# The attention branch of a hybrid block, turned, normalised and mixed one head later, with its PV halves added on GpSimd

## The chip, the cores and the metric

One core of a Trainium2 chip runs the program. The metric is device time in microseconds (us); the kernel is timed in whole executions, and one further execution is recorded by the hardware profiler. PE is the matrix engine (TensorE), DVE is VectorE, ACT is ScalarE, POOL is GpSimd, SP is SyncE, whose queue starts the transfers. Every engine runs its own instructions in the order in which they are written, and waits on semaphores for the others.

## The reference

All arrays are float32, the sequence has 1024 rows and the model 1024 columns. Cut to what matters here:

```python
h = rmsnorm(x, norm_gain)
a_u, a_v, a_z, b_q, b_k, b_v, b_z, i_q, i_k, i_w = split_cols(h @ w_in, IN_SIZES)
ya = spatial_gating(a_u, a_v, ...)                  # first branch, 512 columns
q, k = rmsnorm(b_q), rmsnorm(b_k)                   # 8 query heads of 64, one key head
yb = sparse_attention(q, k, b_v, i_q, i_k, i_w)     # top 256 keys of each row, bias by
                                                    # distance, softmax, times v
mixed = concat([rmsnorm(ya) * silu(a_z), rmsnorm(yb) * silu(b_z)])
out = x + mixed @ w_out
```

## The kernel before, in words

The sequence is cut into 8 tiles of 128 rows, t = 0 to 7. A float32 product is made of three matmuls: each factor is split into a high part of type fp32r (`xT_hi`, `w_hi`, made by ACT) and the rest (`xT_lo`, `w_lo`, made by DVE as a difference).

The first half of the program projects x by the columns of `w_in` and selects the keys. The second half is the attention stage, which this change is about. It runs over 64 heads m = 8t + h, with a loop of the same shape written out on PE, ACT and DVE, so that "head h of tile t" names a stretch on each of them. Tile t looks at the keys of tiles 0 to t only, so the work of a head grows with t.

For one head PE does, in this order: a number of *steps* (three matmuls of 128x512 each), in some heads a transposition for the work around attention, in every second head `pv` (probabilities times v for the last two heads, L1207), `pT` (the head's probabilities transposed, L1192, in two groups from t = 4 on), and `scores(m+2)` (L1098, L1099). ACT copies the high parts of the transposed probabilities (`hi_pT`, L973) and takes the exponential of the next head (`exps`, L957). DVE takes the low parts (`lo_pT`, L1691) and adds the bias to the scores of two heads later while it finds their maximum (`bias_max`, L1681).

Steps are work that does not depend on the head: at first the last projections of z for the second branch (32 of them, `STEPS_BZ`, heads 0 to 10), then the output projection of the tile before (`out_steps`, L1237, 16 for a tile: eight for the first 512 columns, n = 0, and eight for the others, n = 1). Both halves use one PSUM bank, so the first step of n = 1 waits until DVE has added the first half to the residual (`add_res(t, 0)`, L1733).

The second branch leaves attention as `pv` sums in PSUM, with even and odd heads one below the other. `copy_yT` (ACT, L983) copies four heads to SBUF, `turn_y` (PE, L1220) turns them into rows by a matmul with `fold`, a 128x64 matrix that adds the upper and the lower 64 partitions, `y_rows` (DVE, L1708) divides by the softmax sum, `y_square` (ACT) and `y_sums` (DVE, L1715) give the norm, and `finish_b` (POOL, L713 to L725) multiplies by the gate and the norm. `mT` (PE, L1230) then turns both branches, `hi_mix` (ACT) and `lo_mix` (DVE, L1721) split the result, and `out_steps` of that tile can start. `Q_AT`, `MIX_AT` and `YT_AT` say in which head of the next tile the query transposition, `mT` and the two `turn_y` stand:

```python
Q_AT, MIX_AT, YT_AT = 2, 6, (5, 1)
STEPS = {7: 3, 0: 3, 1: 2, 2: 2, 3: 2, 4: 2, 5: 1, 6: 1}
```

All transpositions go through two PSUM banks (`ps_tp`) in turn, in the order of `tp_plan`: each waits until the last one but one has been read by its two readers (an ACT and a DVE instruction).

The second half of `w_out` (eight blocks, `last_w`) is split late: POOL multiplies a block by its gain (L734), ACT rounds it (`hi_w`, L778), POOL takes the difference (L742), for six of the eight. This stands on POOL behind `finish_b(0)`, which multiplies by z into `yz`; that buffer lies over an earlier one, and so waits until the z of the last tiles has been stored. DVE also has selection steps left from the first half (`late`, among them a scan, L1524), which it takes one at a time behind `bias_max` in the heads h = 0, 1, 3, 6 and 7 until they have run out in tile 4.

Of the kernel before, what the change touches and what calls it, by code (L numbers as in the profile page):

```python
# [44 lines left out]
P = 128  # L45
# [8 lines left out]
def hybrid_block(nc, x, norm_gain, w_in, sgu_norm_gain, sgu_w, sgu_b, q_norm_gain, k_norm_gain,  # L54
# [42 lines left out]
    with ctx:  # L97
# [27 lines left out]
        mixT_hi = place("mixT_hi", [P, KB, P], F32R, at=top[0] - 4 * NSTAGE * BANK)  # L125

# [58 lines left out]
        fold = place("fold", [P, DH], F32)  # L185
        nat = place("nat", [P, 2, BANK], F32)
        ysq = place("ysq", [P, B_W], F32, at=top[0] - 8 * BANK)
        yz = place("yz", [P, B_W], F32, at=top[0] - 4 * BANK)
# [5 lines left out]
        yT = place("yT", [P, 4, P], F32, at=top[0])  # L194
# [132 lines left out]
        fold_ready = sem("fold_ready")  # L327
        yT_copied = sem("yT_copied")
# [31 lines left out]
        Q_AT, MIX_AT, YT_AT = 2, 6, (5, 1)  # L360
# [17 lines left out]
        STEPS_BZ = [3] * 10 + [2]  # L378
# [7 lines left out]
        BY_POOL = 6  # L386
# [52 lines left out]
        def _(sp):  # L439
# [84 lines left out]
            def load_z(t):  # L524
                if t >= 2:
                    sp.wait_ge(y_gated, t - 1)
                sp.dma_start(z_in[t % 2], z_dram[rows(t), :].rearrange("p (k c) -> p k c", c=P)
                             ).then_inc(z_loaded[t % 2], 16)
# [57 lines left out]
        def _(pool):  # L586
# [5 lines left out]
            pool.wait_ge(ident_ready, 1)  # L592
            pool.tensor_tensor(fold[:, :], ident[:, 0:DH], ident[:, DH:P], ALU.add).then_inc(fold_ready, 1)
# [111 lines left out]
            def finish_b(t):  # L705

                pool.wait_ge(y_half, 2 * (t + 1))
                pool.wait_ge(z_loaded[t % 2], 16 * (t // 2 + 1))
                if t >= 1:
                    pool.wait_ge(mixB_done, t)  # L710
                else:
                    pool.wait_ge(z_stored[1], 16 * T // 2)
                pool.tensor_tensor(yz[:, :].rearrange("p (k c) -> p k c", c=P), yb[t % 2], z_in[t % 2],  # L713
                                   ALU.mult).then_inc(y_gated, 1)
                pool.wait_ge(y_ss, t + 1)
# [10 lines left out]
                                   yz[:, :].rearrange("p (k a d) -> p k a d", a=2, d=DH),  # L726
# [11 lines left out]
            def last_w_low(k):  # L738

                raw, _, hi, lo = w_block(KB * O2 + k)  # L740
                pool.wait_ge(w_hi_done, KB * O2 + k + 1)
                pool.tensor_tensor(lo, raw, hi.bitcast(F32), ALU.subtract).then_inc(w_lo_done, 1)  # L742

            finish_b(0)
            for k in range(BY_POOL):
                last_w(k)
            last_w_low(BY_POOL - 1)
            for t in range(1, T):
                finish_b(t)
# [3 lines left out]
        def _(act):  # L753
# [3 lines left out]
            def hi_w(n):  # L757
# [18 lines left out]
                if c == O2 and k < BY_POOL:  # L776
                    act.wait_ge(last_w_scaled, k + 1)
                    act.copy(hi, raw).then_inc(w_hi_done, 1)  # L778
                else:
                    act.activation(hi, raw, ACT.Copy, scale=gain).then_inc(w_hi_done, 1)  # L780
# [196 lines left out]
            def copy_yT(t, half):  # L977
# [3 lines left out]
                if n > 0:  # L981
                    act.wait_ge(yT_done, n)
                act.copy(yT[:, :, :], pv_bank(n).rearrange("p (h s) -> p h s", h=4)).then_inc(yT_copied, 1)  # L983

            def y_square(t):
# [3 lines left out]
                else:  # L989
                    act.wait_ge(z_stored[0], 16 * T // 2)  # L990
# [14 lines left out]
            for t in range(T):  # L1005
                for h in range(H):
                    m = head_no(t, h)
                    if m in last_units:
                        tanh_z(last_units[m])
                        w_and(BZ, last_units[m])  # L1010
# [4 lines left out]
                    if h == 0 and t > 0:  # L1015
                        copy_yT(t - 1, 1)
                    if h == 4:
                        copy_yT(t, 0)
# [3 lines left out]
                    if W_FROM <= m < W_FROM + KB:  # L1022
                        hi_w(KB * O2 + m - W_FROM)
                    if h == 2 and t > 0:
                        y_square(t - 1)
            copy_yT(T - 1, 1)
# [780 lines left out]
```

## Time and profile before

| | us |
|---|---|
| median of three runs | 586.42 (585.77 to 588.8) |
| the profiled execution, its own time | 589.77 |
| its span between first and last instruction | 587.7 |
| PE busy within the span | 558.2 |
| DVE, ACT, POOL busy | 440.3, 370.9, 180.4 |

The profiled execution stands 3.35 us above the median, and 2.07 us of its time lie outside the span. Rows of the trace have a start in us from the start of the span and a duration. PE overlaps its matmuls, so what one costs is the distance from its start to the next start, not its duration. The attention stage runs from about 317 us to the end.

### The profile page before, as it was taken

The numbers are of one execution on the slowest core, as the hardware profiler recorded it, in microseconds if no ns is written. First come the engines' busy times: TensorE is split into PE (matmuls) and PEld (weight loads), VectorE is DVE, ScalarE is ACT, GpSimd is POOL, SyncE is SP. The second block draws the span as 40 slices with busy tenths as digits, with TensorE's granted clock in tenths as the row PEclk, the third lists the DMA queues.
The fourth block names the chain that finished last, engine by engine and source line by source line (L and its number), as shares of the span: only waits on it lengthen the run. The fifth ranks groups of instructions, "written<-read, shape, count | busy, mean of one in ns | idle before, by whom it ended". The sixth has DMA issues, their size and how long they took to land.

```text
span 587.7 us, 9068 instructions
## 1 busy us (share of the span) xinstructions
PE 558.2 (95%) x3038; PEld 476.5 (81%) x3038; DVE 440.3 (75%) x1120; ACT 370.9 (63%) x711; POOL 180.4 (31%) x272
## 2 busy tenths in 40 slices
PE   8999999999999999999998985999989999999987
PEld 7997888788788888878886865877878888888876
DVE  4785878998789989998887664879777676667521
ACT  5876677669976677788884554655445565555610
POOL 2660000123289977672200007522102020202030
PEclk9999999999999999999999995999989999999999
DMA  8723100113312112222112362012201201020112
GB/s 238 248 74 89 38 18 19 37 37 108 103 42 55 37 36 55 72 55 54 55 71 90 107 194 76 18 45 64 80 28 37 73 24 53 15 72 1 45 64 71
DMA packets 39981, 39.68 MB, mean 68 GB/s; under 512 B 6144, under 2 KB 28160, under 8 KB 39936
## 3 DMA queue, kind: packets, MB, share of 16 engines
q1 hardware_dynamic: 38896, 39.11, 22.1%
q8 instruction: 24, 0.39, 0.3%
q10 hardware_dynamic: 1040, 0.00, 0.1%
q14 instruction: 21, 0.17, 0.1%
HBM read 30.72 MB, written 8.39 MB: 67 GB/s over the span
## 4 chain that ended last, share of the span: by engine, by line
PE 72%; DVE 18%; ACT 3%; issue 3%; DMA 2%; POOL 1%; DVEq 0%; SPq 0%; POOLq 0%; ACTq 0%
PE ps_proj L1071 32%; PE ps_proj L1237 12%; PE ps_proj L1207 5%; PE ps_lg L1099 5%; PE ps_lg L1098 5%; PE ps_tp L1192 4%; DVE w_lo L1377 2%; PE ps_lg L1237 2%; PE ps_tp L1220 2%; DVE cand L1469 2%; DVE xT_lo L1691 1%; PE ps_tp L1230 1%; DVE rank L1458 1%; PE ps_tp L1156 1%; DMA stage<-in_w_in_dram 1%
## 5 line engine op out<-in xcount | busy, mean ns | idle before, releaser
L1071 PE MATMUL ps_proj<-w_hi,xT_hi 128*128 128x512 f32 (+1 forms) x432 | 164.3, 380 | 2.1 <-DVE w_lo L1377 2.1
L1071 PE MATMUL ps_proj<-w_lo,xT_hi 128*128 128x512 f32 (+1 forms) x432 | 161.1, 373 | 0.0
L1071 PE MATMUL ps_proj<-w_hi,xT_lo 128*128 128x512 f32 (+1 forms) x432 | 161.0, 373 | 0.0
L919 ACT ACTIVATE ps_lg<-score,cand 128x768 f32<-128x768 f32 (+2 forms) x96 | 96.0, 1000 | 10.3 <-DVE cand L1469 10.3
L1071 PEld LDWEIGHTS ps_proj<-w_hi,xT_hi 128*128 128x128 f32 x432 | 81.4, 188 | 15.4 <-DVE w_lo L1377 3.1
L1071 PEld LDWEIGHTS ps_proj<-w_lo,xT_hi 128*128 128x128 f32 x432 | 81.4, 188 | 14.9
L1071 PEld LDWEIGHTS ps_proj<-w_hi,xT_lo 128*128 128x128 f32 x432 | 81.5, 189 | 12.3
L1691 DVE TENSOR_TENSOR xT_lo<-ps_tp,xT_hi 128x512 fp32r<-128x512 f32 (+3 forms) x96 | 50.7, 553 | 44.7 <-ACT xT_hi L973 44.6
L973 ACT CAST xT_hi<-ps_tp 128x512 fp32r<-128x512 f32 (+3 forms) x96 | 43.6, 483 | 64.1 <-PE ps_tp L1192 63.7
L713 POOL TENSOR_TENSOR yz<-hi_f,lo_f 128x512 f32<-128x512 f32 x8 | 10.3, 1289 | 160.4 <-DVE hi_f L1708 116.4
L1377 DVE SCALAR_TENSOR_TENSOR w_lo<-stage,g_in,w_hi 128x512 fp32r<-128x512 f32 x48 | 43.2, 903 | 11.4 <-ACT w_hi L780 11.1
L1192 PE MATMUL ps_tp<-ident,lo_f 128*128 128x128 f32 x288 | 44.7, 278 | 7.3 <-DVE hi_f L1708 3.4
L858 ACT ACTIVATE nat<-ps_proj,rstd_x 128x512 f32<-128x512 f32 x42 | 28.7, 684 | 35.8 <-PE ps_proj L1071 19.6
L957 ACT ACTIVATE lo_f<-lo_f,negmax 128x128 f32<-128x128 f32 (+7 forms) x64 | 50.3, 785 | 0.3
L1681 DVE CUSTOM_DVE_ANT_0 lo_f<-ps_lg,score 128x384 f32<-128x384 f32 (+5 forms) x48 | 42.5, 884 | 8.4 <-PE ps_lg L1099 8.3
L890 ACT ACTIVATE relu_sb<-ps_lg 128x384 f32<-128x384 f32 (+5 forms) x48 | 36.2, 759 | 18.5 <-PE ps_lg L1099 11.0
L1237 PE MATMUL ps_proj<-w_hi,mixT_hi 128*128 128x512 f32 x112 | 45.7, 408 | 0.9 <-DVE lo_f L1733 0.9
L1422 DVE SCALAR_TENSOR_TENSOR score<-relu_sb,idx_w,score 128x384 f32<-128x384 f32 (+5 forms) x42 | 39.9, 951 | 7.3 <-ACT relu_sb L890 4.9
L1237 PE MATMUL ps_proj<-w_hi,xT_hi 128*128 128x512 f32 x112 | 44.6, 398 | 0.0
L1237 PE MATMUL ps_proj<-w_lo,mixT_hi 128*128 128x512 f32 x112 | 44.5, 397 | 0.0
L1192 PEld LDWEIGHTS ps_tp<-ident,lo_f 128*128 128x128 f32 x288 | 33.9, 144 | 12.2 <-DVE hi_f L1708 5.6
L1098 PE MATMUL ps_lg<-k_hh,xT_hi 128*128 128x512 f32 (+3 forms) x96 | 38.3, 399 | 2.0 <-DVE xT_hi L1586 2.0
(177 smaller groups left out, 1138.7 us busy)
## 6 DMA issues: line engine op xcount, KB each, us to landing
stage<-in_w_in_dram SPq DMA_DIRECT2D x48, 256.0 KB, 2.7
x_in<-in_x_dram SPq DMA_DIRECT2D x8, 512.0 KB, 5.5
lo_f<-in_x_dram SPq DMA_DIRECT2D x7, 512.0 KB, 4.1
out_dram<-lo_f SPq DMA_DIRECT2D x7, 512.0 KB, 3.5
q_scratch<-nat SPq DMA_DIRECT2D x8, 256.0 KB, 2.0
q_in<-q_scratch SPq DMA_DIRECT2D x8, 256.0 KB, 3.6
stage<-in_w_out_dram SPq DMA_DIRECT2D x8, 256.0 KB, 2.8
z_scratch<-nat SPq DMA_DIRECT2D x8, 256.0 KB, 2.1
```

The source lines that it names most:

```text
L890: act.activation(relu_sb[:, m % 2, 0:keys(t)], ps_lg[m % 2][:, 0:keys(t)], ACT.Relu).then_inc(relu_done, 1)
L919: act.activation(ps_lg[i % 2][:, 0:keys(t)], score[:, sc_off[t]:sc_off[t] + keys(t)], ACT.Sign, bias=cand[:, t:t + 1].bitcast(F32), scale= ...
L957: act.activation(rows, rows, ACT.Exp, bias=negmax[:, t % 2, h:h + 1], scale=-1.0, accum_out=den[:, t % 2, h:h + 1]).then_inc(exp_done, 1)
L973: act.copy(probsT(xT_hi, m)[:, blocks, 0:P], ps_tp[tp_slot[("p", t, h, g)]][:, 0:P * nb].rearrange("p (b s) -> p b s", b=nb)).then_inc(pT_ ...
L1071: mm = pe.matmul(ps_proj[u % 2][:, 0:n], a[:, k, rows], b[:, k, 0:n], start=(k == 0 and i == 0), stop=(k == KB - 1 and i == 2))
L1098: pe.matmul(bank[:, a:b], stack[:, h, :], hh[:, a:b], start=True, stop=False)
L1192: mm = pe.transpose(bank[:, P * (b % 4):P * (b % 4 + 1)], probs[m % 2][:, b, :], ident[:, :])
L1237: mm = pe.matmul(out_bank(t, n), a[:, k, :], b[:, k, :], start=(k == 0 and i == 0), stop=(k == KB - 1 and i == 2))
L1377: dve.scalar_tensor_tensor(out=lo, in0=raw, scalar=gain, in1=hi.bitcast(F32), op0=ALU.mult, op1=ALU.subtract).then_inc(w_lo_done, 1)
L1422: dve.scalar_tensor_tensor(out=row, in0=r, scalar=idx_w[:, t, h:h + 1], in1=row, op0=ALU.mult, op1=ALU.add).then_inc(score_acc, 1)
L1681: dve.tensor_tensor_reduce(probs[m % 2][:, 0:t + 1, :], blocks(ps_lg[m % 2][:, 0:keys(t)]), blocks(d), -(2.0 ** -(h + 1)), BIG, ALU.add, A ...
L1691: dve.tensor_tensor(probsT(xT_lo, m)[:, blocks, 0:P], ps_tp[tp_slot[("p", t, h, g)]][:, 0:P * nb].rearrange("p (b s) -> p b s", b=nb), pro ...
```

## The change

Six things are changed together.

1. The fold goes. `split_y` (ACT) now makes four copies of 64x256 instead of one of 128x512, so that the two halves of each head lie on the same partitions; `add_parts` (POOL) adds them, and `turn_y` (PE) is two plain transpositions of 128x128 instead of eight matmul instructions of 128x64.
2. The second branch moves by a head: the query transposition from h = 2 to 4, `turn_y` from h = 5 and 1 to 6 and 2, `mT` from 6 to 7, `y_square` and `y_sums` from 2 to 3, `add_res(t-2, 0)` from the front of h = 1 to the end of h = 2, `add_res(t-2, 1)` from 6 to 7. With `mT` in an odd head no `pv` stands between it and `pT`; instead `scores(m+2)` goes ahead of it in that head.
3. Steps are dealt out anew; one goes ahead of the transposition, the others behind it. The last projections of z now reach to head 14.
4. In the heads that finish a unit of these projections, the tanh (ACT) and the product (DVE) go behind the head's own work.
5. POOL no longer scales the last weights for ACT. ACT scales and rounds by itself, two blocks in a head at m = 15 to 18; DVE takes the difference of blocks 0 and 1, POOL of blocks 2 to 7, all six in one piece between the second `add_parts` of tile 1 and `finish_b(1)`.
6. The gated rows go into the buffer of z (`z_in`) instead of `yz`.

The core of the diff:

```diff
-        Q_AT, MIX_AT, YT_AT = 2, 6, (5, 1)
+        Q_AT, MIX_AT, YT_AT = 4, 7, (6, 2)
-        STEPS_BZ = [3] * 10 + [2]
+        STEPS_BZ = [3] * 2 + [2] * 13
-        BY_POOL = 6
+        BY_DVE = 2
...
                 pool.wait_ge(z_loaded[t % 2], 16 * (t // 2 + 1))
+                pool.tensor_tensor(z_in[t % 2], yb[t % 2], z_in[t % 2], ALU.mult).then_inc(y_gated, 1)
+                pool.wait_ge(y_ss, t + 1)
                 if t >= 1:
                     pool.wait_ge(mixB_done, t)
-                else:
-                    pool.wait_ge(z_stored[1], 16 * T // 2)
-                pool.tensor_tensor(yz[:, :].rearrange("p (k c) -> p k c", c=P), yb[t % 2], z_in[t % 2],
-                                   ALU.mult).then_inc(y_gated, 1)
-                pool.wait_ge(y_ss, t + 1)
...
             def last_w(k):
...
                 raw, gain, hi, lo = w_block(KB * O2 + k)
-                pool.wait_ge(last_w_loaded[k // 4], 64)
+                pool.wait_ge(w_hi_done, KB * O2 + k + 1)
                 pool.tensor_scalar(raw, raw, gain, 1.0, ALU.mult, ALU.mult).then_inc(last_w_scaled, 1)
-                if k > 0:
-                    last_w_low(k - 1)
+                pool.wait_ge(last_w_scaled, k - BY_DVE + 1)
                 pool.tensor_tensor(lo, raw, hi.bitcast(F32), ALU.subtract).then_inc(w_lo_done, 1)
+            def add_parts(t, half):
+                n = 2 * t + half
+                pool.wait_ge(y_parts_done, n + 1)
+                if n > 0:
+                    pool.wait_ge(yT_done, n)
+                pool.tensor_tensor(yT[:, :, :], y_parts[:, 0, :, :], y_parts[:, 1, :, :],
+                                   ALU.add).then_inc(yT_added, 1)
...
-            def copy_yT(t, half):
+            def split_y(t, half):
...
                 act.wait_ge(pv_done, 2 * (n + 1))
...
-                act.copy(yT[:, :, :], pv_bank(n).rearrange("p (h s) -> p h s", h=4)).then_inc(yT_copied, 1)
+                heads = pv_bank(n).rearrange("p (h s) -> p h s", h=4)
+                for odd in range(2):
+                    for low in range(2):
+                        last = act.copy(y_parts[HALF * odd:HALF * (odd + 1), low, :, :],
+                                        heads[HALF * low:HALF * (low + 1), odd:4:2, :])
+                last.then_inc(y_parts_done, 1)
...
             def turn_y(t, half):
...
-                for h in range(4):
-                    mm = pe.matmul(bank[:, DH * h:DH * (h + 1)], yT[:, h, :], fold[:, :], start=True, stop=True)
+                for pair in range(2):
+                    mm = pe.transpose(bank[:, P * pair:P * (pair + 1)], yT[:, pair, :], ident[:, :])
...
-            STEPS = {7: 3, 0: 3, 1: 2, 2: 2, 3: 2, 4: 2, 5: 1, 6: 1}
+            STEPS = {0: 3, 1: 3, 2: 2, 3: 2, 4: 2, 5: 2, 6: 2, 7: 0}
...
+                    mixing = h == MIX_AT and t > 0
+                    if mixing and m + 2 < T * H:
+                        scores(*divmod(m + 2, H))
+                    if steps:
                         next(pending, None)
+                    if h == Q_AT and t + 1 < T:
+                        qT(t + 1)
...
-                    if h == MIX_AT and t > 0:
+                    if mixing:
                         mT(t - 1, 0)
                         mT(t - 1, 1)
+                    for _ in range(steps - 1):
+                        next(pending, None)
...
-                    if h == 1 and t > 1:
-                        add_res(t - 2, 0)
-                    if h == 6 and t > 1:
+                    if h == 7 and t > 1:
                         add_res(t - 2, 1)
...
                     if t >= 4 and m + 2 < T * H:
                         bias_max(*divmod(m + 2, H))
-                    if h == 2 and t > 0:
+                    if h == 2 and t > 1:
+                        add_res(t - 2, 0)
+                    if h == 3 and t > 0:
                         y_sums(t - 1)
```

Three places show how the instructions move. The first is DVE in heads 1 to 3 of tile 5. `ISA` is `bias_max` with the reading of its maximum, `xT_lo<-ps_tp,xT_hi` is `lo_pT`, the row with `ps_proj` is `add_res(3, 0)`, `xT_hi<-ps_tp,gq,xT_hi` the queries of the next tile, `yss<-ysq` is `y_sums`. Before:

```order
L1733 TENSOR_TENSOR lo_f_58<-ps_proj,lo_f_58 128x4x128
L1691 TENSOR_TENSOR xT_lo<-ps_tp,xT_hi 128x4x128
L1691 TENSOR_TENSOR xT_lo<-ps_tp,xT_hi 128x2x128
L1681 ISA lo_f_58,negmax<-ps_lg,score 128x6x128
L1681 ISA negmax 128x1
L1586 SCALAR_TENSOR_TENSOR xT_hi<-ps_tp,gq,xT_hi 64x4x128 x2
L1691 TENSOR_TENSOR xT_lo<-ps_tp,xT_hi 128x4x128
```

And after, from the rows of the second `turn_y` in head 2 on:

```order
L1710 RECIPROCAL rden<-den 128x4
L1713 TENSOR_TENSOR hi_f_58<-ps_tp,rden 128x2x128
L1696 TENSOR_TENSOR xT_lo<-ps_tp,xT_hi 128x4x128
L1696 TENSOR_TENSOR xT_lo<-ps_tp,xT_hi 128x2x128
L1686 ISA lo_f_59,negmax<-ps_lg,score 128x6x128
L1686 ISA negmax 128x1
L1738 TENSOR_TENSOR lo_f_59<-ps_proj,lo_f_59 128x4x128
```

`add_res(3, 0)` stood ahead of a head's `lo_pT` and `bias_max`; now it stands behind both.

The second is PE in the head of tile 5 that turns the mixed rows (`L1230` before, `L1229` after, is `mT`); `L1237` is a step, `L1207` a row of `pv`, `L1192` is `pT`, `L1098` and `L1099` are `scores`. Before, with ten of the twelve rows of `pv` left out:

```order
L1237 MATMUL ps_proj<-w_lo_51,mixT_hi 128x512
L1230 MATMUL ps_tp<-ident,y_a 128x128 x4
L1230 MATMUL ps_tp<-ident,hi_f_57 128x128 x4
L1207 MATMUL ps_proj<-xT_hi,v_hl 128x256
L1207 MATMUL ps_proj<-xT_lo,v_hl 128x256
...
L1192 MATMUL ps_tp<-ident,lo_f_58 128x128 x6
L1098 MATMUL ps_lg<-k_hh,xT_hi 128x512
```

After:

```order
L1099 MATMUL ps_lg<-k_hh,xT_hi 128x512
L1100 MATMUL ps_lg<-k_ll,xT_hi 128x512
L1099 MATMUL ps_lg<-k_hh,xT_hi 128x384
L1100 MATMUL ps_lg<-k_ll,xT_hi 128x384
L1229 MATMUL ps_tp<-ident,y_a 128x128 x4
L1229 MATMUL ps_tp<-ident,hi_f_58 128x128 x4
L1193 MATMUL ps_tp<-ident,lo_f_59 128x128 x6
L1236 MATMUL ps_proj<-w_hi_50,mixT_hi 128x512
```

Between `mT` and `pT` stood twelve rows of `pv`; now there is nothing, and `scores` stand ahead.

The third is POOL from the end of `finish_b(0)` (`hi_f_58<-lo_f_59,yr`) to the start of `finish_b(1)`, after the change. `yT<-y_parts` are the two `add_parts` of tile 1, `L728` scales a block of the last weights and `L730` takes its difference; the pair stands six times.

```order
L719 TENSOR_TENSOR hi_f_58<-lo_f_59,yr 128x4x128
L738 TENSOR_TENSOR yT<-y_parts 128x256 x2
L728 TENSOR_SCALAR hi_f_58<-hi_f_58,g_out 128x2x256
L730 TENSOR_TENSOR w_lo_51<-hi_f_58,w_hi_49 128x512
...
L706 TENSOR_TENSOR lo_f_59<-hi_f_58,lo_f_59 128x4x128
L710 TENSOR_SCALAR yr<-yss 128x8
```

The next `add_parts`, of tile 2, stands behind `finish_b(1)`. Before, the same six pairs stood behind `finish_b(0)`, and nothing that POOL did there was needed by `turn_y`.

## Rows read from the trace of the kernel before

**Rows 1.** The page: busy us of PE, share of the span, instructions.

```profile
PE 558.2 (95%) x3038; PEld 476.5 (81%) x3038; DVE 440.3 (75%) x1120; ACT 370.9 (63%) x711; POOL 180.4 (31%) x272
```

**Rows 2.** Waits of PE, 317 to 373.6 us: total, times, longest.

```profile
PE ps_tp L1220 <- ACT yT L983: 4.0, 1, 4.0
PE ps_tp L1192 <- DVE xT_hi L1586: 3.4, 2, 2.9
PE ps_lg L1207 <- DVE xT_lo L1691: 1.7, 2, 1.3
```

**Rows 3.** Waits of PE, 374 to 588 us.

```profile
PE ps_tp L1192 <- DVE hi_f L1708: 3.4, 4, 2.0
PE ps_proj L1237 <- DVE lo_f L1733: 0.9, 1, 0.9
```

**Rows 4.** Timeline of POOL and ACT, 354 to 361 us; idle before, and releaser.

```profile
354.73 1.26 POOL L713 TENSOR_TENSOR yz<-hi_f,lo_f 128x512 f32<-128x512 f32 x1 [43.97 <-DMA z_scratch<-nat]
359.60 1.36 POOL L734 TENSOR_SCALAR hi_f<-hi_f,g_out 128x512 f32<-128x512 f32 x2
360.40 0.62 ACT L778 CAST w_hi<-hi_f 128x512 fp32r<-128x512 f32 x1 [5.59 <-POOL hi_f L734]
```

**Rows 5.** Windows: length, busy us of PE, PEld, DVE, ACT, POOL, granted clock, DMA.

```profile
356.00:362.00 6.00, 1.99 (x10) 1.70 (x9) 1.19 (x5) 1.59 (x4) 5.52 (x7) 0.50 0.26 87
362.00:368.00 6.00, 5.90 (x28) 5.53 (x28) 2.90 (x8) 3.56 (x10) 4.90 (x6) 0.50 0.00 0
434.00:436.00 2.00, 2.00 (x6) 1.52 (x6) 1.96 (x4) 1.36 (x2) 0.00 (x0) 0.50 0.42 128
436.00:438.00 2.00, 2.00 (x14) 1.90 (x13) 0.77 (x2) 0.00 (x0) 0.00 (x0) 0.73 0.01 4
```

**Rows 6.** Timeline of PE in tile 2: turn_y in heads 1 and 5, then pT.

```profile
375.72 1.00 PE L1220 MATMUL ps_tp<-fold,yT 128*128 128x64 f32 x8
...
387.60 1.00 PE L1220 MATMUL ps_tp<-fold,yT 128*128 128x64 f32 x8
388.44 0.50 PE L1192 MATMUL ps_tp<-ident,lo_f 128*128 128x128 f32 x3
```

**Rows 7.** Timeline of PE and DVE, tile 5, behind scores of head 2.

```profile
470.00 0.40 PE L1237 MATMUL ps_proj<-w_hi,mixT_hi 128*128 128x512 f32 x1
471.75 0.69 DVE L1715 TENSOR_REDUCE yss<-ysq 128x8 f32<-128x512 f32 x1
```

**Rows 8.** Timeline of PE and DVE around mT in tile 5.

```profile
479.61 0.48 PE L1098 MATMUL ps_lg<-k_hh,xT_hi 128*128 128x512 f32 x1
...
480.39 0.40 PE L1237 MATMUL ps_proj<-w_hi,mixT_hi 128*128 128x512 f32 x1
...
481.09 0.60 PE L1230 MATMUL ps_tp<-ident,y_a 128*128 128x128 f32 x4
...
481.88 0.36 PE L1207 MATMUL ps_proj<-xT_hi,v_hl 128*128 128x256 f32 x1
...
483.40 0.81 PE L1192 MATMUL ps_tp<-ident,lo_f 128*128 128x128 f32 x6
...
481.67 0.69 DVE L1733 TENSOR_TENSOR lo_f<-ps_proj,lo_f 128x512 f32<-128x512 f32 x1
482.40 1.29 DVE L1721 TENSOR_TENSOR xT_hi<-ps_tp,mixT_hi 128x512 fp32r<-128x512 f32 x2
```

**Rows 9.** The scan: all of line L1524, ns min/median/max, first and last start.

```profile
L1524 DVE TENSOR_TENSOR_SCAN rank<-eq x6: 960/1619/2286, 300.5 to 428.9; 128x384 f16<-128x384 int8 x1, 128x512 f16<-128x512 int8 x1, 128x640 f16<-128x640 int8 x1, 128x768 f16<-128x768 int8 x1
```

**Rows 10.** ACT by line, ns min/median/max: copies (L983, L973), query scaling (L929).

```profile
L983 ACT COPY yT<-ps_proj x12: 585/586/588, 386.4 to 561.8; 128x512 f32<-128x512 f32 x12
...
L973 ACT CAST xT_hi<-ps_tp x96: 254/543/606, 321.1 to 558.1; 128x512 fp32r<-128x512 f32 x48, 128x128 fp32r<-128x128 f32 x16, 128x256 fp32r<-128x256 f32 x16, 128x384 fp32r<-128x384 f32 x16
...
L929 ACT ACTIVATE xT_hi<-ps_tp,gq x16: 669/684/687, 311.8 to 499.3; 64x512 fp32r<-64x512 f32 x16
```

**Rows 11.** POOL's differences of the last weights: line L742, ns.

```profile
L742 POOL TENSOR_TENSOR w_lo<-hi_f,w_hi x4: 1273/1278/2835, 361.1 to 369.2; 128x512 fp32r<-128x512 f32 x4
...
L742 POOL TENSOR_TENSOR w_lo<-lo_f,w_hi x2: 1666/1826/1987, 372.7 to 376.0; 128x512 fp32r<-128x512 f32 x2
```

More of the change, by code:

```diff
@@ L125, in hybrid_block @@
         mixT_hi = place("mixT_hi", [P, KB, P], F32R, at=top[0] - 4 * NSTAGE * BANK)
+        ysq = place("ysq", [P, B_W], F32, at=top[0] - 4 * BANK)
         zone_x = top[0]
@@ L193, in hybrid_block @@
         assert zone_k + 4 * B_W <= top[0]
[L194 removed]
+        yT = place("yT", [P, 2, P], F32)
+        y_parts = place("y_parts", [P, 2, 2, P], F32, at=top[0])
         wT_sgu = place("wT_sgu", [P, G, P], F32)
@@ L775, in hi_w @@
                 raw, gain, hi, _ = w_block(n)
[L776 to L780, printed above, removed]
+                act.activation(hi, raw, ACT.Copy, scale=gain).then_inc(w_hi_done, 1)
             def square_x(t):
@@ L1015, in _ @@
                     if h == 0 and t > 0:
-                        copy_yT(t - 1, 1)
+                        split_y(t - 1, 1)
                     if h == 4:
-                        copy_yT(t, 0)
+                        split_y(t, 0)
                     hi_pT(t, h)
@@ L1021, in _ @@
                         exps(*divmod(m + 1, H))
-                    if W_FROM <= m < W_FROM + KB:
-                        hi_w(KB * O2 + m - W_FROM)
-                    if h == 2 and t > 0:
+                    if m in last_units:
+                        tanh_z(last_units[m])
+                        w_and(BZ, last_units[m])
+                    if W_FROM <= m < W_FROM + KB // 2:
+                        hi_w(KB * O2 + 2 * (m - W_FROM))
+                        hi_w(KB * O2 + 2 * (m - W_FROM) + 1)
+                    if h == 3 and t > 0:
                         y_square(t - 1)
-            copy_yT(T - 1, 1)
+            split_y(T - 1, 1)
             y_square(T - 1)
@@ L1284, in _ @@
                         steps = STEPS_BZ[m] if m < len(STEPS_BZ) else 0
-                    for _ in range(steps):
+                    mixing = h == MIX_AT and t > 0
+                    if mixing and m + 2 < T * H:
+                        scores(*divmod(m + 2, H))
+                    if steps:
                         next(pending, None)
+                    if h == Q_AT and t + 1 < T:
+                        qT(t + 1)
                     if h == YT_AT[0]:
@@ L1297, in _ @@
                     pT(t, h)
-                    if m + 2 < T * H:
+                    if not mixing and m + 2 < T * H:
                         scores(*divmod(m + 2, H))
@@ L1763, in _ @@
                         bias_max(*divmod(m + 2, H))
-                    if h == 2 and t > 0:
+                    if m in last_units:
+                        twice_silu(last_units[m])
+                        lo_w(KB * O1 + last_units[m])
+                    if h == 2 and t > 1:
+                        add_res(t - 2, 0)
+                    if h == 3 and t > 0:
                         y_sums(t - 1)
-                    if W_FROM + BY_POOL <= m < W_FROM + KB:
-                        if m == W_FROM + BY_POOL:
-                            dve.wait_ge(w_lo_done, KB * O2 + BY_POOL)
-                        lo_w(KB * O2 + m - W_FROM)
+                    if m == W_FROM:
+                        for k in range(BY_DVE):
+                            lo_w(KB * O2 + k)
                     if h in (1, 3, 7) or t >= 1 and h in (0, 6):
```

47 lines of the change are left out of this document (16 added, 31 removed).

## The prediction, made before the changed kernel was run

> **What bounds the kernel now.** I read the page first: PE is busy for 95% of the span [rows 1]. A kernel like that gets faster in two ways only, by less work on PE or by fewer and shorter waits of PE, so the next view is the one that sums what PE waited for, cut at 374 us, where tile 2 begins. In tiles 0 and 1 there is one block of three waits: 2.9 us for the queries' low parts, 1.3 us for a head's low parts, 4.0 us for `copy_yT` [rows 2]. From tile 2 on there are only crumbs [rows 3]. The timeline tells why the block is there: POOL starts `finish_b(0)` at 354.73 after waiting for the store of z, is through with it at 359.60 and scales a weight; ACT, whose next instruction in order is the rounding of that weight, sits idle for 5.59 us and only then copies yT [rows 4]. Last I read the granted clock: it is 0.50, the lower level, 1.2 GHz, in the stretch with the waits, and stays there for six more microseconds of nearly full work [rows 5]. Behind the longest wait of [rows 3], 2.0 us, it falls again, to 0.50 and 0.73 [rows 5]. So a long wait costs PE twice.
>
> **What the change takes away.** Three terms.
>
> *Turns.* A `turn_y` takes PE 0.84 us (387.60 to 388.44) [rows 6]. The two transpositions in its place are of the kind of `mT`, eight in 0.79 us (481.09 to 481.88) [rows 8], so 0.20 us. Sixteen turns by 0.64 us are 10.2 us, all of it PE time.
>
> *The block.* ACT no longer waits for POOL to scale, and `finish_b(0)` no longer for z's store, so 2.9 + 1.3 + 4.0 = 8.2 us of waiting go [rows 2]. With them goes the slow clock: at 0.50, half of PE's busy 1.99 and 5.90 us was lost [rows 5], 4.0 us. Together 12.2 us.
>
> *Crumbs.* The later wait of `pT` for `y_rows` (3.4 us in four) goes, because the turn's bank is now read well before it is needed [rows 3]. The clock fall after the longest costs 1.0 us in 434 to 436 and 0.27 of 2 us, 0.5, behind it [rows 5]. 3.4 + 1.5 = 4.9 us.
>
> Sum of gains: 27.3 us. PE's one wait on `add_res`, 0.9 us [rows 3], isn't among them, since waits of this kind come back below.
>
> **What it adds.** Here I followed who stands behind whom.
>
> *add_res at h = 2.* The first step of n = 1 stands in head 3, and waits for `add_res(t-2, 0)`. Before, that stood at the front of head 1 on DVE and was over while PE did the rest of the head. Now it stands behind `bias_max(m+2)`, which cannot begin before PE has finished `scores(m+2)`, its last work of head 2. PE's very next work is the step that waits. So this wait can't be covered at all. In tile 5 of before, PE leaves those scores at 470.00, and the instruction that stands in this place on DVE, `y_sums`, starts at 471.75 [rows 7]; `add_res` takes 0.69 us [rows 8], and 0.06 us is my allowance for the handover. PE would wait 1.75 + 0.69 + 0.06 = 2.5 us. I take 2.5 for tiles 4 to 7 and 2.0 for tiles 2 and 3, whose `bias_max` is narrower: 14.0 us. Bounds: 10 (only `bias_max` and `add_res` in the way) to 17.
>
> *mT without pv.* Before, PE did `pv` for 1.52 us between `mT` and `pT` (481.88 to 483.40), and so came to `pT` after `lo_mix` had freed its bank [rows 8]. Now `pT` stands right behind `mT`. From the end of scores at 480.39, DVE came to `add_res` at 481.67, to `lo_mix` at 482.40, and was through the first of its two at 483.05 [rows 8]: 2.7 us. PE now has one head's scores (0.78 for six blocks, 479.61 to 480.39 [rows 8], so some 0.9 for seven) and `mT` (0.79) to fill it, so it waits 1.0 us at least; with the wider `bias_max` of the next tile's head and a `lo_pT` that waits for ACT ahead of it I take 1.6 for tiles 5 and 6 and 2.1 for tile 7. In tiles 1 to 4 a selection step stands on DVE behind head 6's `bias_max`, just ahead of `add_res` and `lo_mix`; a scan takes 0.96 to 2.29 us [rows 9]. I take 3.6 in tile 1 (the scan, and the last weights of DVE), then 2.1, 2.7, 2.7. Together 16.4 us; bounds 7 (1.0 in each) to 22.
>
> *Head 4.* In one head ACT now has `hi_q` (2 x 0.69) and `split_y`, ahead of `hi_pT`. The four copies are 256 wide, and a copy takes 0.25 us at 128 wide (L973's shortest) and 0.59 at 512 [rows 10]; I put the four at 1.2 us in all, against 0.59 for the one. The next `pT` needs the bank behind both. I count 1.0 us in each of six tiles, 6.0 us; bounds 0 (PE's steps and `pv` cover it) to 9.
>
> *POOL in tile 2.* `turn_y(2, 0)` now needs POOL. POOL takes up the last weights some 1.3 us after head 16's `pT` (my estimate for `split_y`'s four copies and the handover): six scalings of 0.68 [rows 4] and six differences of 1.28 to 1.99 [rows 11] are 11.8 to 16.0 us, `finish_b(1)` takes 4.9 (354.73 to 359.60) [rows 4], the add 0.7. PE wants the result in head 6; four heads take 11.9 us (375.72 to 387.60) [rows 6], so five and a half take 16.4. 18.7 to 22.9 against 16.4 gives a wait of 2.3 to 6.5; I take 3.5.
>
> The Trainium skill, "SBUF — State Buffer", section "Who interferes with whom", speaks against this: a DVE instruction with two SBUF inputs and a GpSimd instruction that reads SBUF hold each other off, for the whole of whichever came first. The trace has one of POOL's differences at 2.83 us where the shortest is 1.27, and agrees so far. By that rule only DVE's late steps and weight differences would delay POOL, and the wait would be near 2.3; were each difference as long as the longest, it would pass 10.
>
> *The rest.* Two turns at the end, of which one is on the path behind the last `pv`: 1.2 + 0.7 in place of 0.6, 1.1 us with what the turn gives back taken above. Heads 0 to 14 have less filler each, and I expect three more waits like the shorter one of the two on the queries (3.4 - 2.9 = 0.5) [rows 2], 1.6 us. The moved SP wait of `load_z`, the tanh and product behind `hi_pT`, and DVE's two differences stand where those engines have time: nothing, or 1 us if that cover is gone.
>
> Sum of losses: 14.0 + 16.4 + 6.0 + 3.5 + 1.1 + 1.6 = 42.6 us. Net +15.3.
>
> Two corrections of nearly one size remain, both chosen and not read. A wait lets ACT and DVE catch up, so the next of the same tile is shorter: I take off 5 us. And some ten of the new waits are 2 us or longer, as the one was that cost 1.5 us of clock; these rows don't tell whether each will be followed by a fall, and a PE at the lower level has shorter waits next, so I put on 4 us, under a third of ten falls. That makes **+14.3 us**. Against the profiled 589.77 it is 604.1; put on the median 586.4, which stands 3.35 lower, **601 us**.
>
> **Rivals.**
>
> - *lo_mix comes in time* (faster). All 16.4 us rest on `pT` waiting for `lo_mix` in head 7. Should DVE be so far ahead that `add_res` starts before PE's second scores end, the wait and two falls (3 us) go: 601 - 19 = 582. It decides from where the waits in head 7 average under 0.3 us. For it: scores stand ahead of `mT`, which is cover that before did not have. Against: DVE's chain starts at a score that PE has just finished, and its length alone, 2.7 us, passes PE's 1.7 [rows 8].
> - *add_res is out of the way.* If DVE reached it before PE's scores end, 14 us and two falls go: 601 - 17 = 584. Against: it stands behind the maximum of those very scores; only the order could undo it.
> - *Heads 0 to 15 run at PE's pace.* If no wait of tile 1 comes (1.6, 3.6 and 1.0 above, and 3 more of the waits that tile 0 has in common), it is 592.
> - *The clock falls after each long wait.* Ten by 1.5 us, and none absorbed, are 15 in place of 4: 11 more, 612. For it: the block of [rows 2] and the longest wait of [rows 3] were both followed by one [rows 5].
>
> **How the numbers follow.** 0.5%, 2.9 us, is about what a measurement of this kernel can tell from no change: same is 583.5 to 589.3. The forecast has 0.62, and its own range is 594 to 608: the four larger losses each half way to their farther bound (2, 4.7, 3 and 1.5 us), taken as independent, are 6.1 us, and a little is left for the rest. Of the rivals the third has 0.10, the fourth 0.10, the first 0.10, the second 0.08. The two lower ones reach to either side of the border of same. Faster: 0.10 + 0.04 of the second, and 0.01 for several terms off together, 0.15. Same: 0.04 of the second, 0.06 from the low ends of the forecast and the third, 0.10. Slower 0.75. The range leaves out the first and the upper end of the fourth: 585 to 612.
>
> **What would show it.** In the trace after: no wait of ACT for POOL near 355 us and the clock at 1.00 there; two transpositions at 0.2 us per turn; in head 3 of tiles 2 to 7 one idle stretch of PE of about 2 to 2.5 us, released by `add_res`; in head 7 one released by `lo_mix`; one of about 3.5 us ahead of `turn_y(2, 0)`, released by POOL; PE's busy time shorter by about 10. The prediction is wrong if those idle stretches in heads 3 and 7 are under a microsecond, or if the time saved up to 374 us is more than twice the 7 to 8 us that its terms give.

## The result, and the profile after

The changed kernel takes 615.93 us in the median of four runs (613.99 to 619.42), the kernel before, with one more run, 587.61. The ratio is 1.0476, 95% interval 1.0436 to 1.0517: 28 us slower. Forecast were 601 us and a range up to 612.

The profiled execution took 619.42 us, 3.5 above its median; the one of before stood 3.35 above the median of its first three runs (2.2 above that of four), so the two can be laid side by side. Their spans differ by 29.8 us. The row of PE on the page, and the whole attention stage, from the first `scores` that wait to the end, as one window of before (first) and of after (columns as in [rows 5]):

```profile
PE 560.3 (91%) x2942; PEld 470.2 (76%) x2942; DVE 440.4 (71%) x1120; ACT 386.0 (63%) x759; POOL 190.1 (31%) x287
```

```profile
317.71:587.70 269.99, 248.16 (x1468) 213.61 (x1468) 171.29 (x356) 133.74 (x295) 51.06 (x52) 0.97 0.20 61
```

```profile
319.23:617.50 298.27, 250.81 (x1372) 208.03 (x1372) 171.28 (x356) 148.92 (x343) 61.15 (x68) 0.94 0.18 55
```

The stage is 28.3 us longer. The other 1.5 us lie ahead of it: the change moves no work there, and the stage begins anywhere from 316.7 to 319.2 us in the thirteen profiles. PE's idle time in the stage is length less busy: 21.8 us before, 47.5 after, 25.6 more. And PE is *longer* busy by 2.7 us, with 96 instructions fewer, where the prediction had it about 10 us shorter. That is the odd number here, and the one to follow. What PE waited for, up to 380 us and behind it (total, times, longest), answers to [rows 2, 3]:

```profile
PE ps_tp L1193 <- DVE xT_hi L1726: 3.4, 1, 3.4
PE ps_tp L1193 <- ACT lo_f L952: 2.9, 3, 1.2
...
PE ps_proj L1236 <- issue: 2.0, 1, 2.0
```

```profile
PE ps_proj L1236 <- DVE lo_f L1738: 12.3, 6, 2.5
PE ps_tp L1193 <- DVE xT_hi L1726: 9.1, 6, 2.4
PE ps_tp L1219 <- POOL yT L738: 4.8, 2, 3.9
PE ps_tp L1193 <- ACT lo_f L952: 3.5, 5, 0.8
```

The first row behind 380 us is the step that waits for `add_res`, the second `pT` that waits for `lo_mix`, the third `turn_y` that waits for POOL, the fourth `pT` that waits for an exponential which stands behind `split_y` on ACT. The wait that the profile puts down to "issue", at 375.65, is the `add_res` wait of tile 2: DVE's `add_res` starts at 374.86 and takes 0.68.

The clock. Two windows of 2 us behind such waits, and one (the last) where it did not fall:

```profile
362.00:364.00 2.00, 2.00 (x6) 1.61 (x6) 1.08 (x4) 1.80 (x5) 0.00 (x0) 0.50 0.77 254
467.00:469.00 2.00, 2.00 (x8) 1.71 (x8) 0.71 (x2) 1.33 (x3) 0.00 (x0) 0.50 0.91 260
484.00:486.00 2.00, 2.00 (x13) 1.69 (x13) 0.00 (x0) 0.10 (x1) 0.00 (x0) 1.00 0.00 0
```

PE is busy for the full 2 us in each. At 0.50 it goes from one matmul of a step to the next in 0.42 us (363.03 to 363.45), at 1.00 in 0.23 (484.34 to 484.57). Over windows of 1 us through the whole stage I summed busy time times what the clock lacked; this *clock loss* is an estimate, as it takes all busy time at 0.50 to be half lost. It is 6.2 us in before, in two stretches, and 16.4 us in after, in eight. Seven of these stand behind the waits that end at 361.5, 388.9, 397.1, 429.1, 466.6, 520.0 and 560.3 us; the eighth begins at 582.2, behind two waits of under 1 us (0.96 and 0.89), and lasts through a third wait, of 1.40.

### The profile page after: what moved, and what is told of

It is laid out like the page before. It is cut to its first block, busy times and chain, and to the rows that moved or that the text cites. A ratio compares the mean times of both kernels' runs of the same rounds, so it can differ in the third digit from the quotient of the medians.

```text
span 617.5 us, 8956 instructions
## 1 busy us (share of the span) xinstructions
PE 560.3 (91%) x2942; PEld 470.2 (76%) x2942; DVE 440.4 (71%) x1120; ACT 386.0 (63%) x759; POOL 190.1 (31%) x287
## 4 chain that ended last, share of the span: by engine, by line
PE 63%; DVE 19%; ACT 7%; issue 6%; POOL 3%; DMA 1%; SPq 0%; POOLq 0%; DVEq 0%; ACTq 0%
PE ps_proj L1072 30%; PE ps_proj L1236 11%; PE ps_tp L1193 5%; PE ps_proj L1208 4%; PE ps_lg L1100 4%; PE ps_lg L1099 4%; DVE w_lo L1382 2%; PE ps_lg L1236 2%; ACT y_parts L981 2%; ACT xT_hi L968 2%; DVE cand L1474 2%; DVE lo_f L1686 1%; DMA stage<-in_w_in_dram 1%; DVE xT_lo L1696 1%; ACT lo_f L952 1%
## 5 line engine op out<-in xcount | busy, mean ns | idle before, releaser
L1193 PE MATMUL ps_tp<-ident,lo_f 128*128 128x128 f32 x288 | 47.8, 296 | 20.2 <-DVE xT_hi L1726 12.4
L1236 PE MATMUL ps_proj<-w_hi,mixT_hi 128*128 128x512 f32 x112 | 49.8, 445 | 14.2 <-DVE lo_f L1738 12.3
L1193 PEld LDWEIGHTS ps_tp<-ident,lo_f 128*128 128x128 f32 x288 | 35.6, 150 | 29.6 <-issue 14.1
L738 POOL TENSOR_TENSOR yT<-y_parts 128x256 f32<-128x256 f32 x16 | 11.8, 736 | 141.6 <-ACT y_parts L981 141.6
L1236 PE MATMUL ps_proj<-w_hi,xT_hi 128*128 128x512 f32 x112 | 46.6, 416 | 0.0
L1236 PE MATMUL ps_proj<-w_lo,mixT_hi 128*128 128x512 f32 x112 | 46.4, 414 | 0.0
L1099 PE MATMUL ps_lg<-k_hh,xT_hi 128*128 128x512 f32 (+3 forms) x96 | 38.5, 402 | 2.0 <-DVE xT_hi L1591 2.0
```

The costliest lines, as they stand in the source:

```text
L1099: pe.matmul(bank[:, a:b], stack[:, h, :], hh[:, a:b], start=True, stop=False)
L1193: mm = pe.transpose(bank[:, P * (b % 4):P * (b % 4 + 1)], probs[m % 2][:, b, :], ident[:, :])
L1236: mm = pe.matmul(out_bank(t, n), a[:, k, :], b[:, k, :], start=(k == 0 and i == 0), stop=(k == KB - 1 and i == 2))
```

## The experiments

Times are medians; "before" was run again beside each group (587.8, 588.5 and 588.2 us). Theory W: the time is lost in PE's new waits and in the low clock that some of them bring.

**e1, add_res early.** In DVE's loop, from the end of head 2 to its front:

```diff
+                    if h == 2 and t > 1:
+                        add_res(t - 2, 0)
                     if h == 7 and t > 1:
                         add_res(t - 2, 1)
...
-                    if h == 2 and t > 1:
-                        add_res(t - 2, 0)
```

> The changed kernel with one thing moved: DVE does add_res(t-2, 0) at the front of head 2, ahead of lo_pT and bias_max, instead of behind them. Theory W (the time is lost in PE's new waits, and again in the low clock that follows some of them): the six waits of head 3, 13.3 us in the trace of the changed kernel with the one that the profile calls issue, fall under 2 us in all, and the two clock falls behind them (520 and 561 us) go: 15 to 17 us less, 599 to 601. Rival A (ACT is the bound, by its fifteen more microseconds of copies): DVE and ACT take as long as before, the wait turns up in the next pT, less than 5 us gained, 611 or more.

598.35 us, ratio 1.0183 (1.0142 to 1.0224), 17.6 us less than the changed kernel for moving six instructions, a little more than theory W had said. The group of `add_res` is nearly gone from PE's waits:

```profile
PE ps_proj L1236 <- DVE lo_f L1738: 1.2, 2, 0.9
PE ps_proj L1236 <- issue: 1.0, 1, 1.0
```

The clock loss, summed as above, went from 16.4 to 7.3 us. ACT had as many copies as before, so rival A is out as the cause of these.

**e2, lo_mix first.**

```diff
-                    if h == 7 and t > 1:
-                        add_res(t - 2, 1)
                     if h == MIX_AT and t > 0:
                         lo_mix(t - 1, 0)
                         lo_mix(t - 1, 1)
+                    if h == 7 and t > 1:
+                        add_res(t - 2, 1)
...
-                    if h in (1, 3, 7) or t >= 1 and h in (0, 6):
+                    if h in (1, 3, 7) or t >= 1 and h in (0, 5):
```

> The changed kernel with two things moved on DVE in the mixing head: lo_mix goes ahead of add_res(t-2, 1), and the selection step of head 6 goes to head 5. Theory W: the waits of head 7 are the length of DVE's chain from the last scores to lo_mix, so they lose 0.7 us of add_res in six tiles and 0.5 to 2 us of the selection step in tiles 1 to 4: 12.4 us become 4 to 6, and one to three of the clock falls behind them go: 7 to 12 us less, 604 to 609. Rival A: ACT's hi_mix and hi_pT are what PE waits for, less than 2 us gained, 614 or more.

611.19 us, 1.038 (1.0322 to 1.0437): 4.7 us less, under what I expected. The wait for `lo_mix` fell from 12.4 us in both stretches to 7.2, but the first step of the next output now waits, 1.1 us in two tiles, for the `add_res` that was put behind (1.16 at 394.10 and 1.07 at 425.89): part of the wait had only moved.

**e3, no scaling by POOL.** From the kernel before, parts 5 and 6, with POOL's six differences left behind `finish_b(0)`. Cut to what matters:

```diff
+                pool.tensor_tensor(z_in[t % 2], yb[t % 2], z_in[t % 2], ALU.mult).then_inc(y_gated, 1)
...
-                pool.tensor_tensor(yz[:, :].rearrange("p (k c) -> p k c", c=P), yb[t % 2], z_in[t % 2],
-                                   ALU.mult).then_inc(y_gated, 1)
...
-                pool.wait_ge(last_w_loaded[k // 4], 64)
+                pool.wait_ge(w_hi_done, KB * O2 + k + 1)
...
-                    act.wait_ge(last_w_scaled, k + 1)
-                    act.copy(hi, raw).then_inc(w_hi_done, 1)
...
+                act.activation(hi, raw, ACT.Copy, scale=gain).then_inc(w_hi_done, 1)
```

> The kernel before with parts 5 and 6 of the change alone: ACT scales and rounds the last weights by itself, POOL only takes the differences (six blocks, behind finish_b(0) as before), and the gated rows go into z's buffer. Theory W: the block of waits at 350 to 361 us (8.2 us) and the low clock behind it (4 to 5 us of PE's time) go and nothing comes instead: 575 to 578. Rival B (the block was cover for a chain that comes next: DVE and ACT need these microseconds anyway in heads 11 to 15): less than 6 us gained, 581 or more.

585.28 us, 0.9966 (0.9942 to 0.999), 7 us more than theory W's upper end, and what rival B had said. Only the third wait of the block went. PE's timeline has the first two still there to the hundredth:

```profile
354.58 0.41 PE L1178 MATMUL ps_tp<-ident,lo_f 128*128 128x128 f32 x2 [2.90 <-DVE xT_hi L1572]
...
356.55 0.58 PE L1193 MATMUL ps_lg<-xT_hi,v_hl 128*128 128x256 f32 x1 [1.33 <-DVE xT_lo L1677]
```

and DVE's timeline says why:

```profile
351.50 0.69 DVE L1651 SCALAR_TENSOR_TENSOR nat<-nat,ps_proj 128x512 f32<-128x512 f32 x1 [1.19 <-ACT nat L853]
352.11 0.75 DVE L1363 SCALAR_TENSOR_TENSOR w_lo<-stage,g_out,w_hi 128x512 fp32r<-128x512 f32 x1
352.90 1.53 DVE L1572 SCALAR_TENSOR_TENSOR xT_hi<-ps_tp,gq,xT_hi 64x512 fp32r<-64x512 f32 x2
```

A unit of the projections ends in head 10. DVE stands still until ACT has its tanh, does the product and a weight, and only then the queries (L1572) whose bank `pT` wants. The clock fell behind these two waits alone as it had with all three: the loss there is 4.5 us here, 4.6 in before.

**e7, and the unit behind the head's work.** e3 with part 4, for example on DVE:

```diff
-                    if m in last_units:
-                        twice_silu(last_units[m])
-                        lo_w(KB * O1 + last_units[m])
                     if h == YT_AT[0]:
...
                         bias_max(*divmod(m + 2, H))
+                    if m in last_units:
+                        twice_silu(last_units[m])
+                        lo_w(KB * O1 + last_units[m])
```

> The kernel before with parts 4, 5 and 6 of the change: as the third run, and with the tanh and the weight of a finished unit on ACT, its product and difference on DVE behind the head's own work. Theory E (the first two waits of the block, 2.9 and 1.3 us, come from the unit that ends in head 10 with this work ahead of the next queries and transposes, and they are what lets the clock fall): both waits go and the low clock at 356 to 366 us with them: 576 to 579. Rival F (the work is needed as soon as it is done, wherever it stands; the wait moves into head 11 or 12): 583 or more.

584.3 us, 0.9929 (0.9899 to 0.9959). The 2.9 us became 0.5, but a `pT` then waited 0.85 us for ACT and `pv` of head 12 2.56 us, and the clock fell behind that. Rival F was right: the wait moved.

**e11, the unit in another head.**

```diff
-        STEPS_BZ = [3] * 10 + [2]
+        STEPS_BZ = [3] * 8 + [2] * 4
```

> The run e7 (the kernel before with parts 4, 5 and 6) with the last projections dealt as eight times three and four times two steps, so that the last unit ends in head 11 and not in head 10, where the next queries are turned. Theory E (the 2.6 us that pv of head 12 still waits, and the low clock behind it, come from the unit's work in the same head as the queries): most of the wait and the fall go, 4 us less: 579 to 581. Rival F (the work has to be done in these heads whichever it is): 583 to 586.

582.19 us, 0.9898 (0.9882 to 0.9914), the fastest of all, 2.1 us less than e7 and between what theory E and rival F had said. The edit also lets the last weights on ACT begin one head later, since they follow the last of these projections. The idle time did not shrink: e7's one wait of 2.56 us and one of 0.85 came back as four of 0.57 to 0.93. But in its profile there is no fall at this place, and the clock loss went from 6.7 to 3.3 us.

**e4, the transpositions alone.** The kernel before with part 1 at the old places:

```diff
-                for h in range(4):
-                    mm = pe.matmul(bank[:, DH * h:DH * (h + 1)], yT[:, h, :], fold[:, :], start=True, stop=True)
+                for pair in range(2):
+                    mm = pe.transpose(bank[:, P * pair:P * (pair + 1)], yT[:, pair, :], ident[:, :])
...
-            finish_b(0)
-            for k in range(BY_POOL):
-                last_w(k)
+            add_parts(0, 0)
+            add_parts(0, 1)
+            finish_b(0)
```

> The kernel before with part 1 of the change alone: four copies by ACT, the add by POOL, two transpositions by PE, at the old places in the heads; POOL's adds stand between its old pieces of work. Theory W: PE has 10 us less to do, but turn_y(t, 0) in head 5 comes within 2 us of the copies of head 4, and the copies and the add need 2.0 us, so waits of 0.2 to 1 us come in eight tiles, 3 to 6 us: 579 to 583. Rival A (the copies on ACT cost more than the matmuls they save): 587 or more.

600.33 us, 1.0212 (1.0166 to 1.0257): 12 us slower where I expected a gain. PE's busy time fell by 6.7 us, but the rows come later, and `pT` waits for the bank that `y_rows` reads (first row), `turn_y` for POOL's add (second) and for the bank that `lo_pT` reads (third):

```profile
PE ps_tp L1213 <- DVE hi_f L1727: 8.4, 8, 2.9
PE ps_tp L1239 <- POOL yT L748: 7.5, 5, 4.3
PE ps_tp L1239 <- DVE xT_lo L1710: 4.2, 6, 1.1
```

Of the 7.5 us, 4.3 stand where PE had waited 4.0 for ACT in before. The time is rival A's (587 or more). PE waits only 1.2 us for ACT directly, but ACT's four copies and POOL's add both make the rows later, and e4 does not part the two. A turn that is cheap on PE is dear here if it must follow the copies by a head: part 1 needs later places, as in part 2, with which PE waits for `y_rows` once, for 0.3 us, in the changed kernel.

**e5, a longer wait.** The changed kernel with a useless reduction ahead of `add_res(t-2, 0)`:

```diff
                     if h == 2 and t > 1:
+                        dve.tensor_reduce(unused[:, t, :], w_hi[O1 % 2][:, 0, :].bitcast(F32).rearrange(
+                            "p (h d) -> p h d", h=H), AX.X, ALU.add)
                         add_res(t - 2, 0)
```

> The changed kernel with one more instruction on DVE in head 2 of tiles 2 to 7, ahead of add_res(t-2, 0): a reduction over 128x512 into an unused buffer, 0.69 us by the like of y_sums. It lengthens the six waits of head 3 from 2.0-2.5 us to 2.7-3.2 us and nothing else; the output stays the same. Theory C (a longer idle time of PE makes a fall of the clock behind it likelier): 4.1 us of idle time, and falls behind five or six of the six in place of two, at 1.6 us each: 625 to 627. Rival D (whether the clock falls has little to do with the length of the wait): 4.1 us alone, 619 to 621.

616.31 us, 1.0488 (1.0453 to 1.0522): like the changed kernel, and outside both expectations. The waits of head 3 grew by 0.6 us each (15.2 us in six behind 380 us with the last step's 0.9, plus 2.6 in tile 2), but `turn_y(2, 0)`, which waits for POOL, lost 2.2 us of its own. In the profile the clock loss was 9.5 us, less than 16.4. Behind the six lengthened waits stand three falls, where the changed kernel had two; theory C had said five or six, and that is refuted. Whether a longer wait makes a fall somewhat likelier, three against two can't tell.

**e6 and e8, the waits undone.** e6 is e1 and e2 together, with the last weights dealt anew; e8 also puts `split_y` behind the exponential:

```diff
                 add_parts(t, 0)
+                if t == 1:
+                    last_w(0)
+                    last_w(1)
                 add_parts(t, 1)
...
                     if m + 1 < T * H:
                         exps(*divmod(m + 1, H))
+                    if h == 0 and t > 0:
+                        split_y(t - 1, 1)
+                    if h == 4:
+                        split_y(t, 0)
```

> The changed kernel with add_res(t-2, 0) early, with lo_mix ahead of add_res(t-2, 1) and the selection step of head 6 in head 5, and with the last weights dealt out anew: POOL takes the differences of blocks 0 to 5, the first two before the second add_parts of tile 1, DVE those of blocks 6 and 7 in heads 4 and 5 of tile 2. Theory W: of the 47 us of PE's waits about 12 (head 3), 5 to 7 (head 7) and 3 to 4 (turn_y of tile 2) go, and the clock loss falls from 16 to about 5 us; with the turns this ends near or under the kernel before: 583 to 590. Rival A (ACT): 595 or more, the waits move to the exponentials.

> As the second run of this group, and ACT does split_y behind hi_pT and the exponential of heads 0 and 4 instead of ahead of them. Theory W: the 6.4 us that PE waits for the exponentials of ACT (and 1 to 3 us of the waits for low parts in head 5) go, and turn_y, two heads later, still finds its rows ready: 4 to 8 us less than the second run, 576 to 585. Rival: the pv of the next half, the add on POOL or turn_y wait for the later copies: no gain over the second run, or a loss.

590.87 us, 1.0046 (1.0024 to 1.0068), and 587.2 us, 0.9996 (0.9977 to 1.0015). Both came out slower than I expected, but with the changed kernel's turns and projections kept, 25 to 28 of its 28 us are gone by order and by who takes which of the last weights. In e8 the waits for exponentials (6.1 us in e6) are gone, and those for POOL's add are up from 3.3 to 4.3.

**e9, useless work in the waits.** The changed kernel with transpositions of the identity in front of what waits: 19 in head 3 and 11 in head 7 of tiles 2 to 7, and 32 ahead of `turn_y(2, 0)`:

```diff
+            def fill(n):
+                for _ in range(n):
+                    pe.transpose(ps_pv[:, 2 * P:3 * P], ident[:, :], ident[:, :])
...
+                    if h == 3 and t > 1:
+                        fill(19)
                     if steps:
                         next(pending, None)
...
+                    if mixing and t > 1:
+                        fill(11)
                     pT(t, h)
```

> The changed kernel with useless transpositions of the identity on PE, into a PSUM region that is free there, in front of the instructions that wait: 19 before the first step of head 3 in tiles 2 to 7 (some 1.9 of the 2.0 to 2.5 us), 11 before pT of head 7 in tiles 2 to 7 (1.1 us), 32 before turn_y(2, 0) (3.2 us of 3.9). PE waits for the same things until the same moment, but is busy meanwhile; it has some 20 us more work. Theory C (about a third of what the change lost is not the waits but the low clock that some of them bring): the falls behind these waits go, and the run is 6 to 10 us faster than the changed kernel: 606 to 610. Rival D (the clock falls come whatever PE does there, or cost little): 615 or more.

608.48 us, 1.0344 (1.0323 to 1.0365). PE does 212 instructions more, is 10.6 us longer busy than in the changed kernel, and the kernel is 7.4 us *faster*, as theory C had said and against rival D. The page, and PE's timeline at head 3 of tile 4, where 19 fillers take the place of the wait that ended at 446.88 in the changed kernel:

```profile
PE 570.9 (94%) x3154; PEld 483.0 (80%) x3154; DVE 440.0 (73%) x1120; ACT 385.9 (64%) x759; POOL 190.5 (31%) x287
```

```profile
438.44 0.28 PE L1100 MATMUL ps_lg<-k_ll,xT_hi 128*128 128x128 f32 x1
438.55 2.26 PE L1267 MATMUL ps_proj<-ident 128*128 128x128 f32 x19
440.73 0.47 PE L1236 MATMUL ps_proj<-w_hi,mixT_hi 128*128 128x512 f32 x1
```

The clock loss was 1.7 us in place of 16.4, all of it behind the 3.36 us of tile 1, which had no filler, and at the end. The profiled executions differ by more than the medians, 12.8 us: that of the changed kernel had the lowest mean clock of its four runs, that of e9 the highest of its five.

**e10, the same in e8.**

```diff
+                        if t == 2:
+                            pe.wait_ge(y_parts_done, 2 * t + 1)
+                            fill(10)
                         turn_y(t, 0)
...
+                    if mixing and t > 1:
+                        fill(8)
```

> The run e8 with the same useless work, 8 transpositions before pT of head 7 in tiles 2 to 7 and 10 before turn_y(2, 0). Its profile lost 6.7 us to the clock, about half of it behind waits that this does not touch. Theory C: 1 to 3 us faster than that run: 584 to 586. Rival D: no difference, 587 or more.

585.71 us, 0.9956 (0.9936 to 0.9976), as expected, with a clock loss of 1.5 us against 6.7. It beats the kernel before, but not e11.

## Why the prediction was wrong, point by point

**The waits were right.** Predicted were 42.6 us of new idle time, 11.6 us of old (8.2 and 3.4) gone, 5 taken off for catching up: 26.0 us. Measured are 25.6. That the sums meet so closely is in part luck, since the 5 us were chosen and not read; the places are the better test. By place: `add_res` 13.3 us in six tiles (12.3 less the 0.9 of the last step, plus 2.0), predicted 14.0; `lo_mix` 12.4 (3.36 in tile 1, the rest behind 380 us), predicted 16.4, the longest in tile 1 as foreseen; `turn_y(2, 0)` 3.9, predicted 3.5; exponentials and low parts behind ACT's copies 6.4 and 1.2, predicted 6.0. e1, e2, e6 and e8 took most of them away, one after another. In tile 1 the scan stood ahead of `lo_mix`, as predicted (358.88, 1.75 us), but ahead of the scan stood no last weights: it was the product and the weight of the projection unit that part 3 had moved to head 14 (DVE from 357.60 to 358.96).

POOL's six differences lasted 1.27 to 1.30 us each (371.28 to 382.19), all near the shortest of [rows 11], but one scaling between them lasted 1.39 where the other five took 0.69 or 0.70. It stands beside a selection step of DVE whose two inputs both lie in SBUF (timelines of POOL and DVE, after):

```profile
372.56 1.39 POOL L728 TENSOR_SCALAR hi_f<-hi_f,g_out 128x512 f32<-128x512 f32 x1
371.81 1.57 DVE L1537 SCALAR_TENSOR_TENSOR score<-gt,negdist 128x768 f32<-128x768 int8 x1
```

By the rule of the Trainium skill that the prediction weighed ("SBUF — State Buffer", "Who interferes with whom") such a DVE instruction and a GpSimd instruction that reads SBUF contend. This trace agrees: the scaling ends 0.57 us after DVE's step, and 0.7 us were lost, once.

**The step that failed is the clock.** "I put on 4 us, under a third of ten falls", and 5.5 us (4.0 and 1.5) had been booked as regained: 1.5 us less loss in all. Measured in the profiled execution is 10.2 us more (6.2 to 16.4). There were eight falls, not three, and they cost 2.0 us each, not 1.5, since three of them held PE at 0.50 for more than 5 us of work. The prediction counted ten waits of 2 us or more; there were nine of 1.96 and longer, and five of these, not a third, had a fall behind them. The other three falls came behind shorter waits, which it had not counted at all. Together that is 11.7 of the 14.0 us that the forecast lacked in the stage (28.3 against 14.3); the turns, below, are 2.7. e9 shows the clock's part without a sum: it only fills the waits with work, the falls behind them are gone, and the kernel is 7.4 us faster while PE works more. The rival that let the clock fall after each long wait came nearest, 612, and had a chance of 0.10; the spread of the forecast itself was added up from four waits, without the clock.

**The turns gave less.** 10.2 us were predicted. Busy time less clock loss went from 241.9 to 234.4 us, 7.5. A bare turn costs 0.17 us (458.91 to 459.08), close to the 0.20 predicted; but I left out that the first matmul of a step behind a turn lasts until the next 0.31 us (459.08 to 459.39), the following 0.23. With the turn between them two step matmuls take 0.76 us (477.25 to 478.01) instead of 0.46, so a turn costs 0.3 us and not 0.2, 1.6 us over sixteen turns. Where the rest went is open. The same sum fell by 5.5 us in e4, which keeps the old places and the old dealing of the steps, by 6.7 in e8 and by 5.0 in e6, whose idle time in the stage is 31.4 us against 47.5. So neither the new dealing nor starts behind more waits can be shown to have eaten it.

**The block was read wrongly, which the result didn't show.** I gave all 8.2 us to POOL because ACT's idle row named it [rows 4]. e3 took POOL's scaling out and kept 4.2 of them. The rows of before could have told: the first wait ends at 353.50 and the second, of 1.33, at 355.48, so both had begun before POOL's chain did, at 354.73. They hang on the unit that ends in head 10: e7 and e11 move its work, and the waits change place with it, though little of them goes. The change did move it (parts 3 and 4), and the block is gone from the trace after, so the sum came out alike by luck, for another reason; a part of the price is the wait for `lo_mix` in tile 1.

**Why the clock falls after one wait and not after another stays open.** In the changed kernel the waits of 2.38 us at 483.80 and of 2.08 at 411.95 had no fall behind them, those of 1.48 at 397.08 and 2.43 at 519.98 had. The 1.7 us wait of the first `scores` had one behind it in the profiles of e1, e3, e7, e8 and e11, and none in the other eight, before and after among them. e5 lengthened six waits and had three falls behind them in place of two. The four runs of the changed kernel with mean clocks of 0.969, 0.974, 0.980 and 0.972 took 619.42, 614.68, 613.99 and 617.18 us: the lower the clock, the longer the run. The profiled one is the lowest, so the 16.4 us stand for the slowest of the four.

## What to carry to other kernels

Ask of each instruction that is moved on a helper engine whether it now stands behind something that the main engine has only just produced; such a wait has no cover, and its length can be added up from rows before anything is run. Then count each new wait of TensorE twice, once as idle time and once, at the chance and price of the falls that the trace already shows per wait (here seven behind nineteen waits of over 1 us, one more behind a pair of just under 1, 2 us each), as work at half speed; work put into a wait that can't be removed paid here even though it was useless. And when an idle row names an engine, look whether the earlier waits of the same block began before that engine's own chain did: if so, they have another cause.

## What was not expected of the hardware

The same wait at the same place, 1.7 us ahead of the first `scores`, was followed by a low clock in five of thirteen profiles and not in the others. A kernel with 212 more matrix instructions in its waits ran 7.4 us faster. And part of e7's idle time, cut into four waits under 1 us by e11, cost its length and nothing more, where one of 2.56 us had been followed by a granted clock of 0.50 for seven microseconds; yet in the changed kernel two waits of 0.96 and 0.89 us were followed by one too.
